# Ten tiles of the input projections computed as seven block products each, inside the rounds of the state-space scan

### Which function is being tuned?

```python
D_MODEL, SEQ, CONV_KERNEL = 1024, 256, 31
u = h @ w_in[l]                               # h: 256 x 1024, all float32
u_glu, z, xbc, dt_raw, gate_a, gate_b = split_in(u)
y_a = conformer_branch(u_glu, ...)            # depthwise conv of 31 taps, layer_norm, silu, @ w_out
y_b = ssd_branch(z, xbc, dt_raw, ...)         # (scan(xbc) + d * x) * silu(z), rms norm, @ w_out
mix = (jax.nn.sigmoid(gate_a) * y_a + jax.nn.sigmoid(gate_b) * y_b) @ w_o[l]
h = layer_norm(DN_ALPHA * h + mix, ln1_g[l], ln1_b[l])
```

### What does the change do?

Ten tiles (z units 0 to 3 and gate unit 0, rounds 2 to 6) are computed as seven products each, of 512 x 128 weights by 512 x 128 tokens, in three blocks ("first": four products, "second": two, "third": one). Round by round, TensorE does the first blocks of both tiles, the second blocks of both, the third of one, the scan's products, and the third of the other. VectorE forms three weight sums and one in place for each tile, a round ahead, and adds between the blocks; ScalarE copies two quarters of the bank. Four token sums are formed once, ahead of the first glu, and are kept in the residual's room, so that ScalarE's scaled copy to the residual moves behind gate tile 7. The z units go through three buffers, one of them the room in which the gates are kept. The convolution's tap steps are dealt out anew: 53 in the rounds (75 before), 7 behind them, and 33 behind the head norm. The ninth `w_ada` part is loaded behind the `ssm_out` weights. The counters of the later stages start higher by what the new tiles count (not shown).

```diff
-TAPS = (((1, 0, 6),), ((1, 6, 12),), ((1, 12, 23),), ((1, 23, CK),), ((2, 0, 11),), ((2, 11, 22),),
-        ((2, 22, CK), (3, 0, 2)), ((3, 2, 13),))
+TAPS = (((1, 0, 10),), ((1, 10, 17),), ((1, 17, 20),), ((1, 20, 23),), ((1, 23, 26),), ((1, 26, 29),),
+        ((1, 29, CK), (2, 0, 8)), ((2, 8, 22),))
+LATE_TAPS = (((2, 22, 29),), ((2, 29, CK), (3, 0, CK)))
...
+FIRST_BLOCKS, NFAST_IN = 2, 10
+def in_blocks(r):
+    return FIRST_BLOCKS <= r < FIRST_BLOCKS + NFAST_IN // 2
...
-        out += some(name, 2 * u, 2 * u + 2) + [("ssd", r)]
+        if in_blocks(r):
+            out += [(name, 2 * u), ("ssd", r), (name, 2 * u + 1)]
+        else:
+            out += some(name, 2 * u, 2 * u + 2) + [("ssd", r)]
...
+IN_THREE = dict(zip(range(UNIT["z"][0], UNIT["z"][0] + 6), (4, 0, 1, 4, 0, 1)))
...
+    if n in IN_THREE:
+        return IN_THREE[n]
...
+        in_sets = [[v3(arena[:, o + 512 * q:o + 512 * (q + 1)], P) for q in range(3)] for o in (24576, 26112)]
+        in_fixes = [v3(arena[:, o:o + 512], P) for o in (27648, 28160, 23792)]
+        in_tokens = [v3(resid_t[:, 512 * q:512 * (q + 1)], P) for q in range(4)]
+        def weights_at(n):
+            return ga_t if n in IN_THREE and buffer(n) == 4 else bufs[buffer(n)]
...
-            summed_with = {2: (0, 1), 3: (2,), 4: (3,), 5: (4,), 6: (5,), 7: (6, 7), 8: (8,)}
+            summed_with = {2: (0, 1), 3: (2,), 4: (3,), 5: (4,), 6: (5,), 7: (6, 7)}
...
-            stage("z", 4, flat, lambda u: wi[:, :, ds(u * 512 + C_Z, 512)])
-            stage("gate", 4, flat, lambda u: wi[:, :, ds(u * 512 + C_GA, 512)])
+            for name, c in (("z", C_Z), ("gate", C_GA)):
+                for u in range(4):
+                    load(name, u, flat, wi[:, :, u * 512 + c:(u + 1) * 512 + c])
             stage("ssm_out", 4, lambda t: v3(t, 256), lambda u: wso[:, :, ds(u * 256, 256)])
+            wait_read(sp, TILE[in_tile(NFAST_IN - 1)])
+            load_ada(8)
...
+            def in_block(i, block):
...
+                w = v3(weights_at(unit_number(name, t // 2)), 512)
+                s1, s2, s4 = in_sets[i % 2]
+                t1, t2, t3, t4 = in_tokens
+                def raw(k, h, m):
+                    o = (2 * (t % 2) + m) * P
+                    return w[:, 4 * h + k, o:o + P]
+                if block == "first":
+                    open_tile(name, t)
+                    pe.wait_ge(sem_("sums_ready"), i + 2)
+                else:
+                    pe.wait_ge(sem_("fast_fixed"), fast_count("in", "first" if block == "second" else "second", i))
+                for p in BLOCK[block]:
+                    for k in range(4):
+                        left, right = {
+                            "p1": (raw(k, 0, 0), hT[:, k, TOK[0]]), "p2": (raw(k, 1, 0), hT[:, 4 + k, TOK[0]]),
+                            "p3": (s4[:, k, :], hT[:, 4 + k, TOK[1]]), "p4": (raw(k, 1, 1), t4[:, k, :]),
+                            "p5": (s1[:, k, :], t1[:, k, :]), "p6": (s2[:, k, :], t2[:, k, :]),
+                            "p7": (raw(k, 0, 1), t3[:, k, :])}[p]
+                        last = mm(b[:, SLOTS[p], :], left, right, start=k == 0, stop=k == 3)
+                last.then_inc(tile_done if block == "third" else sem_("fast_part"), 1)
...
-                unit_512(name, u, hT)
+                i = 2 * (rnd - FIRST_BLOCKS)
+                if in_blocks(rnd):
+                    for block in ("first", "second"):
+                        in_block(i, block)
+                        in_block(i + 1, block)
+                    in_block(i, "third")
+                else:
+                    unit_512(name, u, hT)
                 b = v3(open_tile("ssd", rnd)[:], T)
                 for c in range(TT):
...
+                if in_blocks(rnd):
+                    in_block(i + 1, "third")
             unit_512("gate", 2, hT)
...
-            wait_all_read(act, "h")
-            f(resid_t[:], hT_t[:], ACT.Copy, scale=ALPHA).then_inc(sem_("resid_ready"), 1)
...
-            def read_whole(name, t):
+            def read_whole(name, t, i=None):
                 b = wait_tile(act, name, t)
+                if i is not None:
+                    act.wait_ge(sem_("fast_fixed"), fast_count("in", "third", i))
                 dst, func, scale = (z_t, ACT.Silu, 1.0) if name == "z" else (ga_t, ACT.Tanh, 0.5)
                 f(dst[:, t * 512:(t + 1) * 512], b[:], func, scale=scale).then_inc(read_sem(name, t), 1)
+            def copy_in(i):
+                act.wait_ge(sem_("fast_part"), part_count("in", "first", i))
+                if i >= 3:
+                    act.wait_ge(sem_("fast_fixed"), fast_count("in", "third", i - 3))
+                name, t = in_tile(i)
+                f(in_fixes[i % 3][:, 0:4:2, :], v3(bank[TILE[name, t] % NB][:], P)[:, 0:4:3, :], ACT.Copy
+                  ).then_inc(sem_("fast_copied"), 1)
...
+                    if c and in_blocks(rnd):
+                        copy_in(2 * (rnd - FIRST_BLOCKS))
...
+                i = 2 * (rnd - FIRST_BLOCKS)
+                if in_blocks(rnd):
+                    copy_in(i + 1)
                 for t in (2 * u, 2 * u + 1):
...
-                        read_whole(name, t)
+                        read_whole(name, t, i + t % 2 if in_blocks(rnd) else None)
...
+            act.wait_ge(tile_done, TILE["gate", 7] + 1)
+            f(resid_t[:], hT_t[:], ACT.Copy, scale=ALPHA).then_inc(sem_("resid_ready"), 1)
...
+            t1, t2, t3, t4 = in_tokens
+            b11, b12, b21, b22 = (hT[:, 4 * h:4 * h + 4, tok] for h in range(2) for tok in TOK)
+            wait_all_read(dve, "h")
+            do(tt(t1, b12, b11, ALU.subtract))
+            do(tt(t2, b22, t1, ALU.subtract))
+            own.add(tt(t4, b21, t2, ALU.subtract))
+            own.wait()
+            tt(t3, b22, b12, ALU.subtract).then_inc(sem_("sums_ready"), 1)
             glu(0)
...
+            def sum_in(i, some=range(4)):
...
+                n, j = unit_number(name, t // 2), t % 2
+                w = weights_at(n).rearrange("p (k j m c) -> p k j m c", k=KD, j=2, m=2)
+                a11, a12, a21, a22 = (w[:, 4 * h:4 * h + 4, j, m, :] for m in range(2) for h in range(2))
+                s1, s2, s4 = in_sets[i % 2]
+                for q in some:
+                    if q == 0:
+                        dve.wait_ge(dense_in[buffer(n)], arrived(n))
+                        if i >= 2:
+                            dve.wait_ge(sem_("fast_part"), part_count("in", "first", i - 2))
+                        do(tt(s1, a21, a22, ALU.add))
+                    elif q == 1:
+                        do(tt(s2, s1, a11, ALU.subtract))
+                    elif q == 2:
+                        do(tt(s4, a12, s2, ALU.subtract))
+                    else:
+                        tt(a21, a11, a21, ALU.subtract).then_inc(sem_("sums_ready"), 1)
...
+            def in_first(i):
+                b, f = in_places(i)
+                dve.wait_ge(sem_("fast_copied"), copy_count("in", i))
+                tt(f[:, 3, :], f[:, 0, :], b[:, 2, :], ALU.add).then_inc(sem_("fast_fixed"), 1)
+                dve.wait_ge(sem_("fast_fixed"), fast_count("in", "first", i))
+                own.add(tt(f[:, 1, :], f[:, 3, :], f[:, 2, :], ALU.add))
+            def in_second(i):
+                b, f = in_places(i)
+                dve.wait_ge(sem_("fast_part"), part_count("in", "second", i))
+                own.wait()
+                tt(f[:, 3, :], f[:, 3, :], b[:, 2, :], ALU.add).then_inc(sem_("fast_fixed"), 1)
+            def in_third(i):
+                b, f = in_places(i)
+                wait_tile(dve, *in_tile(i))
+                dve.wait_ge(sem_("fast_fixed"), fast_count("in", "second", i))
+                do(tt(b[:, 0:2, :], f[:, 0:2, :], b[:, 0:2, :], ALU.add))
+                tt(b[:, 2:4, :], f[:, 3:4, :].to_broadcast([P, 2, P]), b[:, 2:4, :], ALU.add
+                   ).then_inc(sem_("fast_fixed"), 1)
+            def some_taps(slices):
+                for p, a, b in slices:
+                    if a == 0:
...
-                decay_step(rnd, 0)
-                decay_step(rnd, 1)
+                i = 2 * (rnd - FIRST_BLOCKS)
                 if name == "xbc":
+                    some_taps(TAPS[rnd][0:1])
+                    decay_step(rnd, 0)
+                    decay_step(rnd, 1)
+                    if rnd == 1:
+                        sum_in(0)
                     xbc_conv(2 * u)
                     xbc_conv(2 * u + 1)
-                for p, a, b in TAPS[rnd]:
-                    if a == 0:
-                        first_tap(p)
-                    taps(p, max(a, 1), b)
-                skip(rnd)
-            taps(3, 13, 20)
+                    if rnd == 1:
+                        sum_in(1)
+                    skip(rnd)
+                elif in_blocks(rnd):
+                    more = i + 2 < NFAST_IN
+                    some_taps(TAPS[rnd][0:1])
+                    decay_step(rnd, 0)
+                    in_first(i)
+                    if more:
```

(67 more changed lines are left out.)

### What did one profiled run look like?

How to read it: one execution, slowest core, us unless ns; L and a number is a source line. 1 busy time by engine, 2 the same in 40 slices (tenths; PEclk the granted TensorE clock), 3 DMA queues, 4 the chain that set the end, 5 groups by cost and what they waited for, 6 DMA issues and landing times.

```text
span 1308.8 us, 20373 instructions
## 1 busy us (share of the span) xinstructions
PE 1280.7 (98%) x7963; PEld 924.3 (71%) x7978; DVE 769.1 (59%) x1590; ACT 341.5 (26%) x748; POOL 55.6 (4%) x60
## 2 busy tenths in 40 slices
PE   8999999999999999999999999999999999999997
PEld 6888888888889999999895898743334334443332
DVE  4798586893575998786787876234323333333232
ACT  3232544330203222300553431223112111121112
POOL 0001113000000011100000000000000000000001
PEclk9999999999999999999999999999999999999999
DMA  8979333334786545356535157689999999999995
GB/s 282 374 279 337 129 113 130 129 129 156 265 310 208 180 152 171 95 130 236 193 129 189 69 202 292 262 307 375 428 429 427 427 429 426 428 427 427 424 422 215
DMA packets 123741, 351.11 MB, mean 268 GB/s; under 512 B 4865, under 2 KB 66561, under 8 KB 110337
## 3 DMA queue, kind: packets, MB, share of 16 engines
q1 hardware_dynamic: 122032, 348.68, 69.9%
q10 hardware_dynamic: 1616, 1.14, 0.3%
HBM read 348.76 MB, written 1.05 MB: 267 GB/s over the span
## 4 chain that ended last, share of the span: by engine, by line
PE 84%; DVE 7%; DMA 5%; issue 1%; ACT 1%; DVEq 1%; POOLq 0%; POOL 0%; ACTq 0%
PE bank L981 28%; PE bank L1604 22%; PE bank L1286 9%; PE bank L1034 6%; DMA arena<-in_w_gate 5%; PE bank L1302 3%; PE bank L1572 3%; PE bank L1694 3%; PE bank L1406 2%; DVE arena L2340 1%; PE bank L1381 1%; DMA dense<-in_w_in 1%; PE bank L1224 1%; PE bank L1328 1%; PE bank L1366 1%
## 5 line engine op out<-in xcount | busy, mean ns | idle before, releaser
L981 PE MATMUL bank<-hT,dense 128*128 128x256 f32 x1152 | 252.2, 380 | 0.8 <-ACT hT L1795 0.8
L981 PEld LDWEIGHTS bank<-hT,dense 128*128 128x128 f32 x1152 | 217.7, 190 | 34.1 <-issue 4.9
L1604 PE MATMUL bank<-arena,scratch 128*64 128x512 f32 x768 | 189.0, 599 | 3.9 <-DMA arena<-in_w_gate 3.9
L981 PE MATMUL bank<-arena,dense 128*128 128x256 f32 x704 | 153.9, 380 | 0.2 <-DVE arena L2461 0.2
L981 PEld LDWEIGHTS bank<-arena,dense 128*128 128x128 f32 x704 | 133.3, 190 | 19.6 <-issue 1.8
L1604 PEld LDWEIGHTS bank<-arena,scratch 128*64 128x64 f32 x768 | 59.4, 138 | 102.4 <-issue 94.6
L1604 PE MATMUL bank<-arena,hT 128*64 128x512 f32 x416 | 113.4, 595 | 0.7 <-ACT hT L2154 0.7
L2340 DVE SCALAR_TENSOR_TENSOR arena<-arena,par 128x256 f32<-128x256 f32 x240 | 99.4, 487 | 2.1 <-DVE arena L2313 1.9
L3093 DVE TENSOR_TENSOR scratch<-scratch,bank 128x512 f32<-128x512 f32 x64 | 41.2, 684 | 91.9 <-PE bank L1694 90.4
L3111 DVE SCALAR_TENSOR_TENSOR resid<-bank,lamp,resid 128x512 f32<-128x512 f32 x32 | 24.0, 751 | 94.3 <-PE bank L1604 94.3
L1604 PEld LDWEIGHTS bank<-arena,hT 128*64 128x64 f32 x416 | 34.7, 137 | 62.3 <-issue 60.0
(11 more groups left out here) (451 smaller groups left out, 1877.1 us busy)
## 6 DMA issues: line engine op xcount, KB each, us to landing
arena<-in_w_down SPq DMA_DIRECT2D x22, 2048.0 KB, 25.1
arena<-in_w_gate SPq DMA_DIRECT2D x21, 2048.0 KB, 22.8
dense<-in_w_in SPq DMA_DIRECT2D x18, 2048.0 KB, 8.5
arena<-in_w_up SPq DMA_DIRECT2D x15, 2048.0 KB, 22.9
arena<-in_w_ada SPq DMA_DIRECT2D x12, 2048.0 KB, 12.4
dense<-in_w_up SPq DMA_DIRECT2D x10, 2048.0 KB, 21.4
arena<-in_w_up SPq DMA_DIRECT2D x14, 1024.0 KB, 22.1
dense<-in_w_ffn_up SPq DMA_DIRECT2D x12, 1024.0 KB, 7.7
```

Of the source, the lines that this page charges most:

```text
L981: last = mm(dst, chunk(k, m), src[:, k, :], start=k == 0, stop=k == k_n - 1)
L1604: last = mm(dst[e * CAP:(e + 1) * CAP, :], tokens(k, e), w[e][k], start=k == 0, stop=k == k_n - 1)
```

### How fast was the old version?

| | before |
|---|---|
| time, median of 3 runs | 1310.08 us (1309.92 to 1311.38) |
| the profiled execution | 1310.57 us, its span 1308.8 us |
| TensorE busy over the span | 1280.7 us (98%) |
| VectorE busy | 769.1 us (59%) |
| ScalarE busy | 341.5 us (26%) |
| DMA, mean | 268 GB/s |
| granted TensorE clock, mean | 0.997 of full speed |

### What was expected?

The prediction took TensorE to set the time in the rounds: 7.2 + 1.1 - 2 - 2.4 = 3.9 us saved, giving 1306.0 us, range 1302.0 to 1310.5.

### Did it help?

Run time went up by 0.81%.

The changed kernel takes 1321.59 us (median of 4 runs, 1319.25 to 1322.72), the kernel before 1310.59 us (median of 4 runs): ratio 1.0081, 95% interval 1.0064 to 1.0099. It is slower by about 11 us.

A forecast was written before the change was run, and what follows sets the result against it.

The forecast's parts named there:

- The gain of 0.72 us per tile, taken from the up stage: Rounds: ten tiles at the up stage's 6.28 us instead of 7.0 save TensorE 0.72 us each, 7.2 in all.
- Round 6 as a place where it will not fit, at 2.4 us: Round 6: eight tap steps (6.5 us) between the two tiles' additions make TensorE's second block wait some 2.4 us.
- The step that says VectorE is busy near 13.5 us of a round of 16.1 us, so that its work fits: Rounds: from 11.46 us busy, fewer taps give back 6.5, weight sums add 5, small operations about 3; it fits.
- The 2 us of waits in round 2: Round 2 begins with VectorE still at the sums of round 1, costing about 2 us.
- the 1.1 us that would come back ahead of round 3: Taps held TensorE 1.09 us ahead of round 3; with three tap steps in round 2 instead of eleven, this may return.
- The strongest way to the other side: Five rounds each wait about 2 us for ScalarE and VectorE; with the two places, 1316 us; slower overall had 0.10.
- The taps behind the head norm and the token sums: 33 tap steps (27 us) fit beside three output tiles (41.5 us); token sums fall in VectorE's idle time at the start.
- Nothing taken off beyond these two places: Beyond rounds 2 and 6 nothing is deducted, since later stages start when buffers come free and should move along whole.

The follow-up runs named there:

- the twelve alone: Against the changed kernel, the twelve tap steps at the head of rounds 2 to 5 moved behind the head norm; 1319.29 us, ratio 1.0067.
- another kernel: Changed kernel with no tap steps in rounds 2 to 5, two in round 6, eight more ahead of the head norm, twelve more behind; 1316.05 us.
- round 6 bare: Against the changed kernel, only the eight tap steps between round 6's two additions moved behind the head norm; 1314.49 us, ratio 1.0032.

### Why was the prediction wrong?

The main cause of the 11 us is that other work of VectorE in the rounds stood ahead of the additions on which the seven products depend, so that TensorE stood idle, 13.2 us in rounds 2 to 6 against 1.1 us before. The largest part is round 6: eight tap steps of the convolution between the additions for its two tiles made TensorE wait 3.9 us, and its clock then fell to 0.51 for 5.4 us. With these eight steps moved behind the head norm, and nothing else, the kernel took 1314.49 us instead of 1321.59, and round 6 took 14.95 us instead of 21.56.

- **The gain of 0.72 us per tile, taken from the up stage.** Right in kind, too large by a quarter. Where round 6 ran with no wait it was 14.95 us for 16.06 us before, so 1.1 us for two tiles and not 1.44 (in rounds 3 and 4 without taps it was 1.3 and 0.7). The products of the two tiles do save 1.5 us (14.01 us before, 112 records at 0.112 us now); the other 0.4 us is probably lost at the seams, where the scan's products stand between the blocks. All ten tiles so would give about 5.5 us, not 7.2.
- **Round 6 as a place where it will not fit, at 2.4 us.** The mechanism was right and the size was not; this is the term of the sum that missed by most. The eight steps took 6.3 us, as priced, but TensorE waited 3.9 us for them, and then 24 records took 0.222 us each instead of 0.112, 2.6 us more. Taking them away shortened the round by 6.6 us and the kernel by 7.1. The price of the clock was missing from the sum altogether. By the Trainium skill, "TensorE: Matmul & The Clock Gate", section "Part 1: The HAM clock gate", the array runs at 1.2 or at 2.4 GHz by how busy it has been; the trace agrees, with 0.51 right behind the idle time and 1.00 in the same round once it has none.
- **The step that says VectorE is busy near 13.5 us of a round of 16.1 us, so that its work fits.** This step failed. (Its own terms, 11.5 less 6.5 plus 5 plus 3, add up to 13.0, and there are ten small additions on VectorE, not twelve; both are small.) It took round 4 for all rounds: VectorE was busy 13.7 us of 15.7 us there, but 17.0 of 17.5 in round 3 and 20.5 of 21.0 in round 5. And busy time was the wrong measure: in round 6, with 13.9 us busy of 21.6, TensorE had its longest wait. It priced a tap step at the 0.81 us of a stretch in which GpSimd was idle. In the changed kernel the steps stand at the head of the round, where GpSimd does its own work: three of them took 2.5, 5.5, 3.7 and 8.4 us in rounds 2 to 5, and TensorE waited 3.0 and then 1.25 us in round 5. With GpSimd's products of y with silu(z) left out, the three steps of round 5 took 3.34 us, that round fell from 21.0 to 17.8 us, and the time to 1318.94 us. The kernel before had the same collisions in its round 5 (a decay product took 1.76 us for 0.68), but TensorE had 14 us of products to do meanwhile, and no wait.
- **The 2 us of waits in round 2, and the 1.1 us that would come back ahead of round 3.** The first was right (0.82 and 1.26 us). The second was wrong: the wait ahead of the transposes grew from 1.09 to 1.60 us, since a bank is now free only after block three, VectorE's last two additions and ScalarE's reading of it.
- **The strongest way to the other side**, 1316 us, by waits of about 2 us in each of the five rounds for ScalarE's copy and VectorE's addition in a row, was nearer the truth than the forecast. The waits add up to 13.2 us, but in the changed kernel the two large ones stood behind tap steps, and not behind copy and addition alone.
- **The taps behind the head norm and the token sums** cost nothing, as said: after 33 steps VectorE still stood idle for 9.96 us. The room was not much larger: with twelve more steps behind the head norm and eight more ahead of it, TensorE waited 2.1 us for the convolution's sum, and the clock fell behind that wait too. With the twelve alone it did not wait.
- **Nothing taken off beyond these two places.** The forecast was 3.9 us faster and the result 11.0 us slower, so 14.9 us were missing. An estimate from the waits and the lengths of the rounds: 4.2 us for round 6 (6.6 for 2.4), 4.3 for the two waits of round 5, 1.4 for those of rounds 3 and 4 (0.97 and 0.44), 1.7 for the smaller gain, 1.6 ahead of round 3, and 1.0 outside rounds 2 to 6. That makes 14.2 us.

The rest of the account: 7.1 us for round 6 and 2.65 us for GpSimd's z products, each by a run of its own and not run together, are 9.75 of the 11.0 us, and would leave the kernel about where it was before the change, not ahead of it. (The 2.65 us are a difference of medians whose ranges overlap; the trace has 3.3 us in round 5.) What keeps it from being faster is only partly shown. With rounds 2 to 6 bare of taps but two, round 5 still took 20.75 us and round 2 19.75 us, and the time was 1316.05 us. Putting the additions for the second tile ahead of the weight sums moved the waits but not the time (1314.93 against 1314.49 us, and 1314.62 against 1316.05 us with another deal of the taps).

That VectorE had too much work is not what the traces of these kernels without taps show. In the kernel of 1314.62 us VectorE was busy 13.6 of the 20.2 us of round 5, and it stood idle for 3.7 us, waiting for ScalarE's exponential, just before TensorE's wait of 2.07 us. Four weight sums had stood ahead of the last addition for the tile before; ScalarE reads that tile next, and works for 5.4 us until the copy on which the next addition depends is done. In the kernel of 1316.05 us, in which the additions still came behind the sums, four weight sums stood ahead of the second tile's addition in round 5, and TensorE waited 2.65 us there. So in both orders the sums stood ahead of some hand-over. No run here took the weight sums away, and none put them behind every hand-over or moved ScalarE's copy forward. What a better order would give stays open, and no variant came below the kernel before.

### What carries over to other kernels?

A change that trades TensorE time for VectorE work puts VectorE on TensorE's path several times per tile, so price VectorE's queue, and that of any engine in between (here ScalarE), by what stands ahead of each hand-over and not by its busy share. Take the duration of a filler from the stretch in which it will run, beside the GpSimd work of that stretch. A wait of TensorE of a few us may have to be priced with slow products behind it: here 3.9 us became 6.6, and 2.1 us became 3.8.

### What did the runs show of the hardware?

- VectorE operations with two SBUF inputs took longer beside GpSimd's products of 128x512: 1.34 to 1.49 us for 0.49 us (128x256, beside products of 1.45 us), and 1.76 us for 0.69 us (128x512).
- The clock fell behind the wait of 3.89 us, to 0.51 for 5.4 us, and behind one of 2.08 us, in another kernel, to 0.68 for 5.4 us. Behind 3.00 us in round 5 of the changed kernel it stayed at 1.00 (the round's window), and with round 6 bare, behind 2.99 us at nearly the same place, it was 0.70 over the next 5.7 us. The length of the wait alone does not decide it in these traces.
